# Loading the first weights as plain f32 pieces and casting them on two engines, in a hybrid RG-LRU and gMLP layer

**Profile.** The page is one execution under the profiler, slowest core; times in us unless marked ns, Lnnn a source line. Parts: engine busy times, 40 slices in busy tenths (PEclk is TensorE's granted clock), DMA queues, the critical chain, the costliest instruction groups (busy, mean ns, idle before and its releaser), DMA issues.

```text
span 575.6 us, 7575 instructions; the slowest of 8 cores (571.8 to 575.6 us)
## 1 busy us (share of the span) xinstructions
PE 472.9 (82%) x2456; PEld 235.0 (41%) x2498; DVE 446.1 (77%) x443; ACT 374.3 (65%) x379; POOL 136.5 (24%) x138
## 2 busy tenths in 40 slices
PE   0213399999998997897989979988889799999992
PEld 0203255564444444353444444443444344444441
DVE  1201378998535999999999999999999978787784
ACT  1302467553379989999899899899998970212211
POOL 3100213321201116207225054171150320101101
PEclk9999599999999999998999989999989899999997
DMA  7999999400232312952846826626210593555532
GB/s 143 191 199 200 261 189 211 38 1 1 20 38 27 38 19 37 122 53 50 102 42 92 83 38 70 91 52 60 22 38 1 176 314 133 183 186 197 202 147 110
DMA packets 56054, 60.08 MB, mean 104 GB/s; under 512 B 40272, under 2 KB 40272, under 8 KB 55632
## 3 DMA queue, kind: packets, MB, share of 16 engines
q0 software_dynamic: 43920, 22.29, 33.9%
q1 hardware_dynamic: 12096, 37.31, 19.0%
HBM read 70.33 MB, written 14.68 MB: 148 GB/s over the span
## 4 chain that ended last, share of the span: by engine, by line
PE 62%; DVE 16%; DMA 9%; issue 8%; ACT 3%; another core or an unknown queue 2%; DVEq 0%; POOL 0%; POOLq 0%; ACTq 0%; SPq 0%
PE ps L835 19%; PE ps L881 19%; PE ps L814 8%; DMA adaW<-ada_w 7%; PE ps L824 6%; DVE xc L554 6%; PE ps L865 5%; DVE ti L567 3%; DVE ps L627 2%; PE ps L894 2%; ACT ti L418 2%; DMA xmT<-wo 1%; DVE gub L622 1%; DVE xcb L561 1%
## 5 line engine op out<-in xcount | busy, mean ns | idle before, releaser
L835 PE MATMUL ps<-xmT,wr 128*128 128x512 bf16 x751 | 172.4, 378 | 5.1 <-ACT ti L418 4.2
L835 PEld LDWEIGHTS ps<-xmT,wr 128*128 128x128 bf16 x768 | 73.4, 97 | 94.5 <-issue 9.5
L824 PE MATMUL ps<-xmT,wr 128*128 128x388 bf16 x384 | 70.9, 344 | 20.4 <-DVE V L634 20.4
L554 DVE SCALAR_TENSOR_TENSOR xc<-ps,par,xc 128x770 f32<-128x770 f32 x72 | 72.0, 1017 | 5.0
L268 POOL DMA_DIRECT2D wr<-w_in x32 | 30.5, 953 | 159.4 <-PE ps L835 149.4
L824 PEld LDWEIGHTS ps<-xmT,wr 128*128 128x128 bf16 x384 | 38.6, 102 | 50.6 <-issue 26.6
L814 PE MATMUL ps<-W,xmT 128*128 128x512 bf16 x248 | 56.1, 380 | 1.8 <-DVE Bt L679 0.7
L567 DVE SCALAR_TENSOR_TENSOR ti<-ti,xc 128x2307 f32<-128x2307 f32 x16 | 40.2, 2548 | 11.1 <-ACT ti L418 11.1
L894 PE MATMUL ps<-ystg,xs 128*128 128x128 f32 x144 | 22.6, 322 | 31.8 <-DVE xs L663 16.3
L352 POOL TENSOR_TENSOR ti<-ti 128x1024 f32<-128x1024 f32 x14 | 33.1, 2365 | 58.5 <-DVE gub L622 58.5
L865 PE MATMUL ps<-xcb,wg 128*128 128x512 bf16 (+1 forms) x153 | 39.9, 356 | 6.0 <-DVE xcb L561 2.8
(11 more groups left out here) (107 smaller groups left out, 751.1 us busy)
## 6 DMA issues: line engine op xcount, KB each, us to landing
xin<-x SPq DMA_DIRECT2D x16, 512.0 KB, 11.4
wr<-w_in POOLq DMA_DIRECT2D x32, 256.0 KB, 5.7
out<-tr SPq DMA_DIRECT2D x16, 512.0 KB, 2.9
adaW<-ada_w POOLq DMA_DIRECT2D x3, 2048.0 KB, 35.0
gub<-x SPq DMA_DIRECT2D x8, 512.0 KB, 4.0
a<-x SPq DMA_DIRECT2D x8, 512.0 KB, 4.2
yspill<-ystg SPq DMA_DIRECT2D x12, 256.0 KB, 2.0
wo<-w_out POOLq DMA_DIRECT2D x3, 1024.0 KB, 13.1
```

The lines of the kernel that those rows point to most:

```text
L554: e.scalar_tensor_tensor(out=xcp, in0=src[:, :, tp:tp + 385], scalar=par[:, P_CW + h * 4 + tp:P_CW + h * 4 + tp + 1], in1=xcp, op0=ALU.mul ...
L824: m = e.matmul(pslice(c + b * 512, 388), lhsT=wr[:, k * 128:(k + 1) * 128], rhs=xmT[:, k * XP + o:k * XP + o + 388], start=(k == 0), stop= ...
L835: m = e.matmul(pslice(c + b * 512, 512), lhsT=wr[:, slot * 1024 + k * 128:slot * 1024 + (k + 1) * 128], rhs=xmT[:, k * XP + o:k * XP + o + ...
```

**Old kernel.**

- median of 3 runs: 576.01 us (575.53 to 577.18)
- the profiled execution: 577.14 us, span of core 0 575.6 us
- the eight cores' spans: 571.8 to 575.6 us
- first v matmul: 70.64 us
- first matmul of `gx`, end of the stage (in the chain): 146.44 us
- busy share of the span: TensorE 82%, VectorE 77%, ScalarE 65%, GpSimd 24%

**Computes.**

```
sh, sc, g = split(silu(c) @ ada_w + b)            # the same from c_ctx for the context
hn   = rmsnorm(x) * norm_g * (1 + sc) + sh
xa, ga, u, v, gb = split(hn @ w_in)               # the context needs xa alone
y_l  = bidirectional RG-LRU of conv4(xa), started from the context's final states
y_s  = gelu(u) * chunk_mix(layernorm(gelu(v)))    # over chunks of 128 tokens
out  = rmsnorm(x + g * (concat(y_l*silu(ga), y_s*silu(gb)) @ w_out))
```

**Change tried.**

`ada_w` (first 2048 columns) and the v columns of `w_in` are now loaded by SyncE as f32, in twelve pieces of 1.05 MB: eight of 128 rows of `ada_w` (rows of 8 KB), then four of `w_in` (half of the columns, four row blocks, rows of 2 KB). They go through four buffers `stg` laid over `V`, which is not yet in use. ScalarE casts one half of each piece and VectorE the other; piece j + 4 waits for both casts of piece j. The bf16 `ada_w` piece lies in one of four places of `adab`, and `pe_mod(k)` accumulates its 16 matmuls as soon as it is cast.

The context is no longer the first pair: slot 4 of nine (`CSLOT`) is the context, the other slots are the pairs of x. In slot 4 no v tile is made. `xa` parts move to slots 5, 7 and the end, the bias table to slot 2.

The v tiles 0 and 1 are made in halves: the first halves of both, which need pieces 8 and 9, ahead of the transposes of the second pair, and the second halves, which need 10 and 11, behind them. GpSimd's slices start when all twelve pieces are cast; the third part of `ada_w` moves into slot 2, gate slices into slot 5.

```diff
+        def stage_in(e, j):
+            dst = stg[j % 4]
+            if j >= 4:
+                e.wait_ge(a_cast, j - 3)
+                e.wait_ge(v_cast, j - 3)
+            if j < 8:
+                e.dma_start(out=dst, in_=adaw_d[j * 128:(j + 1) * 128, 0:2 * D]).then_inc(d_stg[j % 4], 16)
+            else:
+                hf, kk = (j - 8) // 2, (j - 8) % 2
+                e.dma_start(out=k3(dst, 512), in_=winv[:, 4 * kk:4 * kk + 4, 3072 + hf * 512:3584 + hf * 512]).then_inc(d_stg[j % 4], 16)
...
         def sync_program(e):
...
+            for j in range(3):
+                stage_in(e, j)
...
+            stage_in(e, 3)
+            tile_in(e, 0)
+            stage_in(e, 4)
...
+            stage_in(e, 5)
+            tile_in(e, 1)
+            for j in range(6, 10):
+                stage_in(e, j)
+            tile_in(e, 2)
+            tile_in(e, 3)
+            stage_in(e, 10)
+            stage_in(e, 11)
+            tile_in(e, 4)
+            tile_in(e, 5)
...
         def act_program(e):
...
+            act_xm(e, 0)
+            act_wcast(e, 0, 0)
+            act_wcast(e, 0, 1)
+            act_sq(e, 2)
+            act_sq(e, 3)
+            act_wcast(e, 1, 0)
+            act_xm(e, 1)
+            act_wcast(e, 1, 1)
+            for s_ in range(9):
+                if s_ >= 1 and s_ - 1 != CSLOT:
+                    act_v(e, 2 * xpair(s_ - 1) + 1)
...
+                if s_ <= 6:
+                    act_sq(e, 2 * s_ + 4)
+                    act_sq(e, 2 * s_ + 5)
+                if 1 <= s_ <= 7:
+                    act_xm(e, s_ + 1)
+                if s_ != CSLOT:
+                    act_v(e, 2 * xpair(s_))
...
         def pe_program(e):
...
+            for k in range(8):
+                if k == 7:
+                    pe_tr(e, 0)
+                i = pe_mod(e, k)
...
+            pe_v(e, 0, 0)
+            pe_v(e, 1, 0)
             pe_tr(e, 1)
-            e.wait_ge(d_wv, 16)
-            e.wait_ge(v_mod, 2)
...
+            pe_v(e, 0, 1).then_inc(p_v)
+            pe_v(e, 1, 1).then_inc(p_v)
+            for s_ in range(1, 9):
+                if s_ <= 7:
+                    pe_tr(e, s_ + 1)
+                if s_ != CSLOT:
+                    n = 2 * xpair(s_)
+                    pe_v(e, n, 0)
+                    pe_v(e, n, 1).then_inc(p_v)
+                    pe_v(e, n + 1, 0)
+                    pe_v(e, n + 1, 1).then_inc(p_v)
```

More of the change, by code:

```diff
@@ L113, in build_nc @@
         sbrep = gub[:, 0:1024]
+        stg = [V[:, i * 4096:(i + 1) * 4096].bitcast(F32) for i in range(4)]
         fgb = wr[:, 0:2048].bitcast(F32)
@@ L126, in build_nc @@
         d_xin = [sem("d_xin%d" % i) for i in range(6)]
[L127 to L128 removed]
+        d_stg = [sem("d_stg%d" % i) for i in range(4)]
+        d_adg, d_ws, d_rx, d_ru, d_rgb, d_rga = [sem(n) for n in ("d_adg", "d_ws", "d_rx", "d_ru", "d_rgb", "d_rga")]
         d_wg = [sem("d_wg%d" % i) for i in range(2)]
@@ L166, in HEAD_FREE, with xpair @@
             return a + [("xa", h + 1, 0), ("xa", h + 1, 1), ("xa", h + 1, 2)]
+        CSLOT = 4
+        NXA = 4
+        def xpair(slot):
+            return slot if slot < CSLOT else slot - 1
         fill = []
         nf = 0
-        for g in range(1, 9):
-            more = {3: [("bt", 0, 0)], 4: [("xa", 0, 0)], 6: [("xa", 0, 1)], 8: [("xa", 0, 2), ("gx", 0, 0)]}.get(g, [])
-            for x in [("v", 2 * g - 2, 0), ("v", 2 * g - 1, 0)] + more:
+        for s_ in range(9):
+            mine = [] if s_ == CSLOT else [("v", 2 * xpair(s_), 0), ("v", 2 * xpair(s_) + 1, 0)]
+            mine += {2: [("bt", 0, 0)], 5: [("xa", 0, 0)], 7: [("xa", 0, 1)], 8: [("xa", 0, 2), ("gx", 0, 0)]}.get(s_, [])
+            for x in mine:
                 fill.append((2 + nf % 2, x))
@@ L211, in sync_program, with tile_in @@
+        def tile_in(e, t):
+            b6 = t % 6
+            if t // 2 == CSLOT:
+                src = ctx_d[(t % 2) * 128:(t % 2 + 1) * 128, :]
+            else:
+                n = 2 * xpair(t // 2) + t % 2
+                src = x_d[n * 128:(n + 1) * 128, :]
+            if t >= 6:
+                e.wait_ge(v_xs, t - 5)
+            e.dma_start(out=xin[:, b6 * D:(b6 + 1) * D], in_=src).then_inc(d_xin[b6], 16)
         def sync_program(e):
             e.dma_start(out=par[:, P_CT:P_CT + 16], in_=cT_d[:, :]).then_inc(d_ct, 16)
+            for j in range(3):
+                stage_in(e, j)
@@ new lines, in sync_program @@
+            tile_in(e, 3)
[3 more added lines that the diff above has]
+            tile_in(e, 5)
+            e.dma_start(out=par[:, P_LNG:P_LNG + 8], in_=lngT_d[:, :]).then_inc(d_ln, 16)
+            e.dma_start(out=par[:, P_LNB:P_LNB + 8], in_=lnbT_d[:, :]).then_inc(d_ln, 16)
+            e.dma_start(out=sbrep, in_=sbrep_d[:, :]).then_inc(d_sb, 16)
+            e.dma_start(out=par[:, P_CW:P_CW + 32], in_=cwT_d[:, :]).then_inc(d_conv, 16)
+            e.dma_start(out=par[:, P_CB:P_CB + 8], in_=cbT_d[:, :]).then_inc(d_conv, 16)
@@ L233, in sync_program @@
+            for t in range(6, 18):
+                tile_in(e, t)
+            e.dma_start(out=gxb[:], in_=bgrep_d[:, :]).then_inc(d_bg, 16)
             for h in range(6):
@@ L273, in pool_program @@
         def pool_program(e):
[L274 to L277, removed]
             e.memset(ident, 0.0).then_inc(g_idz)
@@ L288, in pool_program @@
             e.wait_ge(g_negh, 1)
-            for t in range(6):
+            for t in range(4):
                 pool_rstd(e, t)
+            e.wait_ge(a_cast, 12)
+            e.wait_ge(v_cast, 12)
             e.dma_start(out=wsTb[:], in_=wsT_d[:, :]).then_inc(d_ws, 16)
[L292 to L296, removed]
-                    load_wg(e, 0)
-                    load_wg(e, 1)
[L299 to L307, removed]
+            load_slice(e, 0, 0, d_rx)
+            for s_ in range(9):
+                if s_ >= 1 and s_ - 1 != CSLOT:
+                    pool_vrs(e, 2 * xpair(s_ - 1) + 1)
+                if s_ <= 6:
+                    pool_rstd(e, 2 * s_ + 4)
+                    pool_rstd(e, 2 * s_ + 5)
+                if s_ != CSLOT:
+                    pool_vrs(e, 2 * xpair(s_))
+                if s_ == 1:
+                    load_slice(e, 1, 2048, d_ru)
+                    load_wg(e, 0)
+                if s_ == 2:
+                    e.wait_ge(p_mod, 1)
+                    e.dma_start(out=k3(adab[:], 1024), in_=adawv[:, :, 2048:3072]).then_inc(d_adg, 16)
+                if s_ == 5:
+                    load_slice(e, 3, 1024, d_rga)
+                    load_slice(e, 2, 4096, d_rgb)
+                    load_wg(e, 1)
             pool_vrs(e, 15)
@@ L450, in act_sq, with act_xm, act_cast, act_wcast @@
             e.activation(out=junk, in_=xin[:, b6 * D:(b6 + 1) * D], func=AF.Square, accum_out=stat[:, t:t + 1]).then_inc(a_ssq)
[L452 to L456, removed]
+        def act_xm(e, s_):
+            gmo, sho = (Q_GMC, Q_MODC) if s_ == CSLOT else (Q_GMX, Q_MODX)
+            o0 = 1 if s_ == CSLOT else X0 + xpair(s_) * 256
+            e.wait_ge(p_tr, 2 * s_ + 2)
+            if s_ == 0:
                 e.wait_ge(v_gm, 2)
-            for k in range(4):
+            for k in range(NXA):
                 e.activation(out=xmT[:, k * XP + o0:k * XP + o0 + 256], in_=pslice(k * 256, 256), func=AF.Identity,
                              scale=der[:, gmo + k:gmo + k + 1], bias=der[:, sho + k:sho + k + 1]).then_inc(a_xm)
+        def act_cast(e, k):
+            e.wait_ge(d_stg[k % 4], 16 * (k // 4 + 1))
+            if k >= 4:
+                e.wait_ge(p_mk, k - 3)
+            e.activation(out=adab[:, (k % 4) * 2048 + D:(k % 4 + 1) * 2048], in_=stg[k % 4][:, D:2 * D], func=AF.Identity).then_inc(a_cast)
+        def act_wcast(e, hf, kk):
+            j = 8 + 2 * hf + kk
+            e.wait_ge(d_stg[j % 4], 16 * (j // 4 + 1))
+            e.activation(out=k3(W16[:], 1024)[:, 4 * kk:4 * kk + 2, hf * 512:(hf + 1) * 512], in_=k3(stg[j % 4], 512)[:, 0:2, :], func=AF.Identity).then_inc(a_cast)
         def act_part(e, k):
@@ L476, in act_program @@
             e.activation(out=csbf, in_=par[:, P_CT:P_CT + 16], func=AF.Silu).then_inc(a_cs)
-            for t in range(4):
-                act_sq(e, t)
+            for k in range(4):
+                act_cast(e, k)
+            act_sq(e, 0)
+            act_cast(e, 4)
             e.wait_ge(d_lam, 16)
@@ L663, in dve_xs, with dve_xm, dve_cast_ada, dve_wcast @@
             e.tensor_scalar(out=xs[:, b3 * D:(b3 + 1) * D], in0=xin[:, b6 * D:(b6 + 1) * D], scalar1=stat[:, 48 + t:49 + t], scalar2=None, op0=ALU.mult).then_inc(v_xs)
[L665 to L669, removed]
+        def dve_xm(e, s_):
+            gmo, sho = (Q_GMC, Q_MODC) if s_ == CSLOT else (Q_GMX, Q_MODX)
+            o0 = 1 if s_ == CSLOT else X0 + xpair(s_) * 256
+            e.wait_ge(p_tr, 2 * s_ + 2)
+            for k in range(NXA, 8):
```

(85 more changed lines are left out.)

95 lines of the change are left out of this document (38 added, 57 removed).

**Effect.** New time over old: 0.9895, so faster.

Five runs each: 570.71 us median against 576.01. The ratio is 0.9895 (95% interval 0.9879 to 0.9912), 6.0 us faster on the scale of 576; the ratios here leave out executions in which one die ran disturbed, and the one profile of such an execution is read on the cores of the other die. The forecast was 567.6, 8.4 faster; the measured time is at the upper end of the main case's own range, 563.5 to 571. The profiled execution took 569.89, the slowest core (core 4) 568.4.

What follows compares the result with a forecast made beforehand. DMA engines bound the kernel until 66, then TensorE and VectorE together from 70.6 to 146.4. First bn 16.5 earlier, less 8.0 for the longer way to `gx`, gives 8.4: 567.6 us from 576.0, range 559.5 to 573.5.

Steps and rivals of the forecast that it cites:

- main case: Whole kernel: 567.6 us, chance 0.50, own range 563.5 to 571 (loads at 290 to 320 GB/s, tile 7 waiting 0 to 2).
- Plain loads save hardly anything per byte: Front loads: plain f32 and casting loads run at about the same rate per byte read; 304 GB/s taken.
- upper end of 350: Load rate at the front: 350 GB/s would land tile 5 at 49.9, total 560.8; part of the faster rival, chance 0.2.
- The order of the loads: Front: fewer bytes ahead of the first v matmuls; first bn at 60.35 instead of 76.83, 16.5 us gained.
- The lower clock costs nothing as long as that holds: Front: tile 0's second half, even at TensorE's lower clock, ends by 57.8, before tile 5 sets the bn; otherwise 1.7 us.
- VectorE's stretch: First bn to slot 4's first scaled tile: 34.2 us of VectorE work plus two waits, 36.4, ending at 96.7.
- the wait for tile 7: VectorE, before slot 4: tile 7 is ready at 66.0 but wanted at 64.7, a wait of 1.2 us.
- the 0.97 carried over from before: VectorE, before slot 4: the earlier kernel's bn at 96.36 came 0.97 us late; the same wait is assumed again.
- Slot 4, the term that was mis-sized: TensorE without v tiles stands some 6 us until 96.7; from there 41.3 us to `gx` at 138.0.
- Ring of four: Four load buffers: the slower rival has them starve the queue, 3.4 us a piece, 27 in all, 594.6; chance 0.10.
- queues behind: GpSimd's slices, third part of `ada_w`, gate slices and output bias, issued later, arrive in time: cost nothing.
- heads: After the first stage: unchanged and starting with `gx`, so the 8.4 us gain goes through to the end.

**Why the forecast was right in direction and its gain 2.4 us too high.**

- *Plain loads save hardly anything per byte.* Shown: 319 GB/s plain and 306 cast on the slowest cores, 318 and 314 in the mean. The Trainium skill (DMA: Bandwidth & Descriptors, Issuing engine by pattern) calls the hardware path generally faster; the trace agrees by 1.4% in the mean, though one core reads 324 with casting loads. The Trainium skill's 358 GB/s per core (HBM Reference, Specifications) was not reached over these 50 us; single slices of 1.25 us read up to 383. The prediction's upper end of 350 rests on "343 to 360" for the best slices of the earlier trace rows, which run up to 433; no step of the sum hung on it.
- *The order of the loads.* Right in size: the first bn gained 15.6 in the mean for 16.5 forecast, and on core 0, from whose trace the forecast was made, 16.45 (76.83 to 60.38). That it fits so well is in part luck, as the path was another. The 304 GB/s, "not more", was 319; tile 5, which was to set the bn, landed at 55.6 on core 4, a microsecond before ScalarE came to it; and from 34 us on no load stands in the chain, where ScalarE's and TensorE's serial steps took up the time. Of the 15.6, 13.8 came with casting loads too.
- *"The lower clock costs nothing as long as that holds."* It did not hold. Tile 0 was 0.74 late for the gelu, and the transposes behind the halves were late for TensorE, which is at its limit too. With both put right, 0.9 came back at `gx`.
- *VectorE's stretch.* 36.4 forecast from the first bn to the first scaled tile of slot 4, 34.3 measured (60.95 to 95.25 on core 4): neither the wait for tile 7 nor the 0.97 carried over from before appeared. These 2.1 us too many made up half of what the next term had too little, so the total came out nearer than its parts. VectorE does not hold TensorE alone: easing VectorE gave 1.4 on the way to `gx` for 3.6 less work, starting it earlier 0.1 at `gx`.
- *Slot 4, the term that was mis-sized.* The stall was forecast as some 6 us and was 5.55. What followed was priced at the fast rows, 41.3 from the scaled tile to `gx`, and took 45.35 (95.25 to 140.60). Transposes 3.65 instead of 1.75 and the next v tiles 0.8 more are 2.7 of the 4.0; the matmuls that kept TensorE busy brought 2.2 back. The convolution wait was 1.37 for 0.8; the last 0.7 is not placed. (The transposes ahead of the stall, at 88.14, are those of the pair behind the context, which the prediction calls the context's; its times are right for them.) The prediction had the earlier trace rows with the clock at 0.50 behind a wait and used it at the front only. The Trainium skill (TensorE: Matmul & The Clock Gate, Why this matters for your kernels) advises against idle gaps between bursts of matmuls; the trace agrees, and the gap's price here is its own length and 2.2 us more.
- *Ring of four, queues behind, heads.* No starving with four (97.5%); no wait of TensorE for a slice; 5.6 at `gx` became 6.0 in time.

**What to carry to other kernels.**

Where a stage goes from load bound to compute bound, price each stall that a new order makes twice: by its length, and by what TensorE does slower behind it; then look whether another order of the waiting engine's list closes it. When two engines are both at 95%, easing or starting one of them earlier buys little. Try each part of a new order by itself: here the loads gained, and the context's new place lost 1.9 us at `gx`. A cast moved from the DMA to engines with time to spare saved little per byte: at the first bn the order alone gave 13.8 of the 15.6 us. Over the whole kernel, casting loads in the new order kept 2.0 of the 6.0 us; the tiles that this run holds back cost a part of the rest, which was not measured alone.

**What was not expected of the hardware.**

Matmuls that nobody reads made the kernel faster: 22 of them in a stall of 5.55 us brought 2.2 us, and the transposes behind an idle 0.81 us took 1.94 instead of 3.65. Behind an idle 3.11 us they took from 2.4 to 3.65, by the core.
